# Running the sample tile's first feed-forward block inside that of the first prompt tile, eight-core encoder layer

**Trace summary.** One profiled execution on the slowest core, in us unless ns is written; L12 is line 12 of the kernel. 1 busy time (PEld: TensorE's weight loads), 2 busy tenths in 40 slices (PEclk: granted clock), 3 DMA queues, 4 the chain that ended last, 5 costly groups with the idle time before them and its releaser, 6 DMA issues.

```text
span 3841.8 us, 50824 instructions; the slowest of 8 cores (3788.0 to 3841.8 us)
## 1 busy us (share of the span) xinstructions
PE 3306.3 (86%) x17014; PEld 1538.6 (40%) x17326; DVE 1102.5 (29%) x2580; ACT 1016.3 (26%) x1638; POOL 521.9 (14%) x415
## 2 busy tenths in 40 slices
PE   0239976878989998999989998999899999999976
PEld 0124443344434443444444443444344444444433
DVE  0212223442323223322332322322332233223221
ACT  0012112422242125122432224212522243222320
POOL 1111000100031002200220022100320022001300
PEclk9759986789999999999999998899999999999988
DMA  9999999986524443444434452344344443444322
GB/s 158 152 199 198 200 208 197 148 218 189 185 78 140 140 143 121 133 147 147 139 121 143 137 181 72 120 144 147 121 133 148 143 152 110 145 143 158 96 92 103
DMA packets 244110, 562.27 MB, mean 146 GB/s; under 512 B 38944, under 2 KB 115088, under 8 KB 243856
## 3 DMA queue, kind: packets, MB, share of 16 engines
q1 hardware_dynamic: 140192, 472.97, 39.5%
q0 software_dynamic: 103664, 86.03, 15.7%
HBM read 593.61 MB, written 69.13 MB: 173 GB/s over the span
## 4 chain that ended last, share of the span: by engine, by line
PE 75%; issue 6%; DMA 5%; DVE 5%; ACT 4%; another core or an unknown queue 3%; POOL 1%; DVEq 0%; ACTq 0%; SPq 0%; POOLq 0%
PE ps L565 45%; PE ps L612 16%; PE ps L786 3%; PE ps L972 2%; PE ps L704 2%; DMA ring<-wsc 2%; PE ps L705 2%; PE ps L706 1%; ACT tmpB L488 1%; DMA wsc<-f1g 1%; DMA wsc<-f1d 1%; PE ps L725 1%; DMA wsc<-f1u 1%; ACT tmpB L527 1%
## 5 line engine op out<-in xcount | busy, mean ns | idle before, releaser
L565 PE MATMUL ps<-hT,ring 128*128 128x512 bf16 (+1 forms) x8532 | 1809.6, 372 | 183.1 <-DVE bufABC L600 62.3
L565 PEld LDWEIGHTS ps<-hT,ring 128*128 128x128 bf16 x8712 | 814.4, 102 | 1136.8 <-issue 331.6
L612 PE MATMUL ps<-ring,bufABC 128*128 128x512 bf16 (+1 forms) x2842 | 638.7, 383 | 35.6 <-DMA ring<-wsc 31.0
L598 ACT ACTIVATE sgt<-ps 128x512 f32<-128x512 f32 (+1 forms) x396 | 219.0, 554 | 1112.5 <-PE ps L565 860.6
L600 DVE TENSOR_TENSOR bufABC<-ps,sgt 128x512 bf16<-128x512 f32 (+1 forms) x396 | 250.2, 639 | 840.9 <-PE ps L565 719.3
L612 PEld LDWEIGHTS ps<-ring,bufABC 128*128 128x128 bf16 (+1 forms) x2904 | 285.5, 99 | 384.9 <-issue 52.7
L527 ACT ACTIVATE tmpB<-ps 128x1024 bf16<-128x1024 f32 (+1 forms) x99 | 101.4, 1024 | 1018.2 <-PE ps L612 646.4
L533 DVE TENSOR_TENSOR tmpA<-ps,gb 128x1024 f32<-128x1024 f32 (+1 forms) x51 | 62.3, 1221 | 732.5 <-PE ps L612 573.5
L540 POOL TENSOR_SCALAR tmpA<-tmpA,rstd 128x1024 f32<-128x1024 f32 x20 | 22.4, 1121 | 1697.2 <-DVE tmpA L533 1697.2
L708 ACT ACTIVATE PT<-ps 128x512 bf16<-128x512 f32 (+2 forms) x268 | 149.1, 572 | 133.8 <-PE ps L706 127.3
L510 PE MATMUL ps<-identb,hbuf 128*128 128x128 bf16 (+1 forms) x792 | 53.7, 230 | 109.2 <-ACT hbuf L496 109.0
(11 more groups left out here) (162 smaller groups left out, 2190.1 us busy)
## 6 DMA issues: line engine op xcount, KB each, us to landing
ring<-wsc SPq DMA_DIRECT2D x891, 512.0 KB, 4.0
xbuf<-xp POOLq DMA_DIRECT2D x8, 2048.0 KB, 10.7
yp<-xbuf POOLq DMA_DIRECT2D x32, 512.0 KB, 7.2
wsc<-win POOLq DMA_DIRECT2D x17, 512.0 KB, 68.5
wsc<-f1g POOLq DMA_DIRECT2D x11, 512.0 KB, 53.5
wsc<-f1u POOLq DMA_DIRECT2D x11, 512.0 KB, 58.9
wsc<-f1d POOLq DMA_DIRECT2D x11, 512.0 KB, 64.8
wsc<-f2g POOLq DMA_DIRECT2D x11, 512.0 KB, 63.1
```

What stands on the lines that cost most here:

```text
L565: ins = e.matmul(out=bank(b)[:, 0:NC], lhsT=ring[:, slot, kc * 256 + lc * 128:kc * 256 + (lc + 1) * 128], rhs=rhs_buf[:, kc, 0:NC], start= ...
L598: ACT.emit(lambda e, bg_=bg_, sp_=sp_: e.activation(out=sgt[:, sp_, 0:NC], in_=bank(bg_)[:, 0:NC], func=AF.Silu), reads=pcell(bg_), writes ...
L612: ins = e.matmul(out=bank(b)[:P, :], lhsT=act[:, 2 * j + lc, tt * 128:tt * 128 + P], rhs=ring[:, sd_, lc * 1024 + half * 512:lc * 1024 + ( ...
```

**Timings so far.**

| what | value |
|---|---|
| median of 2 runs | 3826.02 us |
| the profiled execution: time, span | 3843.29 us, 3841.8 us |
| TensorE busy | 3306.3 us (86%) |
| granted TensorE clock, mean of core 0 | 0.930 |
| mean DMA rate | 146 GB/s (562.27 MB) |
| F1 S: first matmul to last down matmul | 85.9 to 281.2 us |
| F1 P0 | 284.4 to 402.0 us |
| F1 P1 | 402.2 to 524.4 us |
| M S | 524.6 to 633.5 us |
| M P0, then F2 S | about 640 to 818, and 822 to 886 us |
| TensorE busy in 100 to 300 us | 71.15 of 200 us |
| granted clock in 150:200, 200:250, 250:300 us | 0.57, 0.53, 0.63 |
| DMA share in 100 to 800 us, by stretches of 50 us | 1.02 to 1.16; 0.48 from 900 us |
| last conversions: issue of the last `wo`, `f2d` piece | 505.6, 765.6 us |
| their median from issue to landing | 80.1, 51.8 us |

**Reference program.**

```python
def swiglu(x, w_gate, w_up, w_down):            # D_MODEL 1024, D_FF 2816
    return (jax.nn.silu(x @ w_gate) * (x @ w_up)) @ w_down

def layer_forward(x, mixer, norm_g, f1_g, f1_u, f1_d, w_in, ln_g, ln_b,
                  w_ba, w_bg, w_o, f2_g, f2_u, f2_d):
    x = x + 0.5 * rms_norm(swiglu(rms_norm(x, norm_g[0]), f1_g, f1_u, f1_d), norm_g[1])
    h = rms_norm(x, norm_g[2])
    q, k, v, u, gv, ga, gb = jnp.split(h @ w_in, SPLIT_POINTS, axis=-1)
    ...
    x = x + rms_norm(merged @ w_o, norm_g[3])
    x = x + 0.5 * rms_norm(swiglu(rms_norm(x, norm_g[4]), f2_g, f2_u, f2_d), norm_g[5])
    return x, state
# reference(): layer_forward is applied to x_prompt (8, 4096, 1024) and, with the same
# weights, to x_sample (16, 16, 1024), which attends to cached keys and values.
```

**Change tried.** Phase F1 S is taken from the schedule. The norm of S is made at the start behind that of P0, into a third buffer, and F1 P0 takes S along: in each gate/up step, behind the matmuls of P0, the same two pieces in the ring are multiplied with the 64 columns of S (banks 4 and 5), and the result goes to `PT`, a buffer of the attention. The down projection of S runs behind that of P0 and reads the eleven down pieces a second time.

```diff
-        hTs = [sb("hT0", ...), sb("hT1", ...)]
+        hTs = [sb("hT0", ...), sb("hT1", ...), sb("hTS", [128, 8, 64], BF16)]
...
-        def ffn(tl, f, gi_post, hi, hooks, early=None):
+        def ffn(tl, f, gi_post, hi, hooks, early=None, co=None):
...
+            if co is not None:
+                actS = PT[:].rearrange("p a b c d -> p (a b c d)")[:, 0:NFC * 64].rearrange("p (f t) -> p f t", f=NFC)
...
+                    if co is not None:
+                        fm_group(sg_, lc, hTs[2], 4, 64, coh)
+                        fm_group(su_, lc, hTs[2], 5, 64, coh)
+                        ACT.emit(lambda e: e.activation(out=stmp[:, 2 + sp_, 0:64], in_=bank(4)[:, 0:64], func=AF.Silu),
+                                 reads=pcell(4), writes=[("stmp", 2 + sp_)])
+                        DVE.emit(lambda e: e.tensor_tensor(out=actS[:, fc, :], in0=bank(5)[:, 0:64], in1=stmp[:, 2 + sp_, 0:64],
+                                                           op=ALU.mult), reads=pcell(5) + [("stmp", 2 + sp_)], writes=ptc)
...
             post_norm(tl, gi_post, 0.5, pool_x=(tl.use_pool and not (f == 1 and tl.t <= 1)))
+            if co is not None:
+                state["cur"] = PHASE_BASE["F%d" % f] + 22
+                for j in range(11):
+                    sd_ = next_piece("d%d" % f)
+                    for half in range(2):
+                        def fn2(e):
+                            ins = None
+                            for lc in range(2):
+                                ins = e.matmul(out=bank(half)[:64, :], lhsT=actS[:, 2 * j + lc, :],
+                                               rhs=ring[:, sd_, lc * 1024 + half * 512:lc * 1024 + (half + 1) * 512],
+                                               start=(j == 0 and lc == 0), stop=(j == 10 and lc == 1))
+                            return ins
+                        PE.emit(fn2, reads=[("ring", sd_)] + ptc, writes=pcell(half))
+                post_norm(co, gi_post, 0.5, pool_x=False)
...
-        sched = [("F1", S), ("F1", PT_[0])]
+        sched = [("F1", PT_[0])]
...
         prenorm_B(tl0, PRE_GI[ph0], 0)
+        prenorm_A1(S)
+        prenorm_A2(S)
+        prenorm_B(S, PRE_GI["F1"], 2)
...
-                ffn(tl, 1, 1, hi, hooks, early=(late_init if k == 0 else None))
+                ffn(tl, 1, 1, hi, hooks, early=(late_init if k == 0 else None), co=(S if k == 0 else None))
```

More of the change, by code:

```diff
@@ L231, in build_program @@
         xsb = sb("xsb", [64, D], F32)
-        hTs = [sb("hT0", [128, 8, TT], BF16), sb("hT1", [128, 8, TT], BF16)]
+        hTs = [sb("hT0", [128, 8, TT], BF16), sb("hT1", [128, 8, TT], BF16), sb("hTS", [128, 8, 64], BF16)]
         hbuf = sb("hbuf", [128, 4, D], BF16)
@@ L584, in ffn @@
             begin_phase("F%d" % f)
+            if co is not None:
+                actS = PT[:].rearrange("p a b c d -> p (a b c d)")[:, 0:NFC * 64].rearrange("p (f t) -> p f t", f=NFC)
+                ptc = [("PT", a_, b_) for a_ in range(2) for b_ in range(2)]
+                coh = hT_cells(co, 2)
             for j in range(11):
```

**Predicted.** DMA engines, saturated by the conversion in the first 525 us, were the bound; F1 P1 starting 57 us earlier, not all of it surviving, left 50 us less than 3826: 3776 us, 8 times in 10 within 3748 to 3812 us.

**After the run.** The edit saved 1.1% of the run time.

The ratio of the kernel with the change to the kernel before is 0.9894, with a 95% interval of 0.9845 to 0.9943: about 40 us of 3826 (0.0106 × 3826). The plain medians are 3807.05 us of eleven runs and 3838.42 us of ten; both sets hold disturbed runs, which the ratio leaves out. The execution that was profiled took 3789.4 us, with a span of 3787.9 us on its slowest core and a median span of 3771.8 and 3765.3 us on the two dies (before: 3819.4 and 3806.2 us).

The account below looks back on a forecast made before the run.

Parts of the forecast that it names:

- The joint steps: F1 P0 behind the late init: nine steps, 9 us each, to about 277 us, TensorE busy throughout at the high clock.
- The fear of a low clock: Joint steps: TensorE stays near granted 0.53 to 0.57, each takes 18 us instead of 9; time ends near 3850 us.
- The down steps of S: Behind P0's down steps: 25 us with about half the pieces in the ring, 4 us for the norm; P0's post norm hidden.
- The late init: Before the nine joint steps: start moves from 90 to about 112 us, end from 173 to near 195 us, 82 us long.
- The part of the gain that was not to survive: End of M S: last output piece lands near 560 us, so M S ends near 580 us instead of 633 us.
- a few us: F2 S, behind M S: it meets the tail of the conversion and loses a few us more.
- All later work: Everything behind F2 S: unchanged, so the sum stays 50 us less than 3826 us.

**Why the prediction was right, and which terms were off.**

**The outcome and its main cause.** The kernel became 1.06% faster (ratio 0.9894, 0.9845 to 0.9943), some 40 us, and the prediction had said 50 us; 3826 us times the ratio is 3785 us, inside its range. The main cause is that the sample tile no longer draws the gate and up pieces of F1 through the ring for itself. When only the order was changed, P0 first and then S with all its own loads, the ratio was 1.0011 (0.9999 to 1.0024), and F1 S took 90 us behind P0, 45 us of them waits for ring loads and for VectorE; with the pieces shared it takes 25 us for its down steps and norm, and 0.46 us in every 3.92 us of the joint steps. At the start of M S the order alone had brought 5 us and the change 43.5 us.

**The joint steps, forecast at 9 us each and at the high clock.** The mechanism was right and the size a little high: a dense one took 7.84 us, and the nine behind the late init 78.6 us together, 8.7 us each, where the forecast has 82 us. The 64-column matmuls were priced at 58 ns from a group at the very start of the kernel before; in the dense joint steps sixteen of them take 0.46 us, 29 ns each. The fear of a low clock did not come true: the granted clock was 1.00 in 228 to 260 us, and 0.89 over 200 to 300 us, where the kernel before had 0.58.

**The down steps of S, forecast at 25 us and 4 us more for the norm, with the post norm of P0 hidden behind them.** Right in kind, 4 us too high: F1 P1 began 25.1 us after P0's last down matmul, 22 us of down steps and 3 us of norm. F1 P1 itself became 6.2 us shorter, as the 6.0 us that TensorE waited for VectorE in it are gone. The prediction counts this gain without naming it: 57 us ahead of 524.6 us is 467.6 us, and it starts M S at 463 us.

**The late init, forecast to start 22 us later and to keep its length of 82 us, as it is a chain of waits for DMAs.** This is the step that failed. It started 23 us later on core 0 (27 us in the median of the cores), but it also became 28 us longer, 111 us instead of 83 us. The second of its two bias loads no longer runs beside conversions of gate and up pieces, but beside those of down pieces, and takes 49 us instead of 25 us. Two shifts bring them together on core 0: the load is issued at 158.8 us instead of 134.0 us, and the conversions of down pieces begin at 123.6 us instead of 136.9 us. This was shown, not argued: with other pieces converted at that time the load took 25.7 us; with the down pieces converted in rows of 256 columns it took 24 to 26 us, and in rows of 1024 columns, with the same DMAs otherwise, 43 to 55 us. Moving the late init ahead of all joint steps did not help (48.2 us for the load), since the conversions of down pieces had begun 21 us before the load there too, and the ratio stayed at 0.9897. F1 P1 therefore began 36 us earlier, and not 57 us.

**The part of the gain that was not to survive: the conversion of the output pieces was to hold the end of M S near 580 us.** This term was placed wrongly. The prediction let the last output piece land near 560 us. With the change it was issued for conversion at 464.1 us, 41 us earlier than in the kernel before, and these pieces landed 77 us behind their issue in the median, so near 541 us by that estimate. No ring load of M S waited for a conversion, and M S began 43.5 us earlier and ended 44.9 us earlier, at 588 us. Nor would 580 us have held it: when the late init was made short by another order of conversions, M S began at 460.0 us and ended at 569.0 us, and on three of the eight cores ring loads waited for an output piece, 10 us at the most. The bound itself is real. With the down pieces converted in rows of 256 columns, the last output piece was issued for conversion at 524.6 us, and M S, begun at 462.5 us, waited for all four and ended at 595 us.

The stronger bound lies further on, where the prediction gave it "a few us". In the same run with the other order of conversions the late init ended 24.5 us sooner and M P0 25 us sooner, but F2 S only 5 us. F2 S took 85 us behind M P0 instead of 65 us, and on core 0 TensorE waited 33.8 us for ring loads in 740 to 890 us instead of 19.3 us.

That 50 us came so near to 40 us is therefore in part luck: M S began 17 us later than forecast (480 and not 463 us), but had it begun there, only about 5 us more would have reached the end of F2 S, by that run. In the time itself the two kernels, 0.9872 (0.9830 to 0.9915) and 0.9894, can't be told apart.

**All later work, forecast as unchanged.** Right: from F2 S on, the distance between the two kernels is 41 us at the milestone and about 40 us in the ratio.

What stays open: why the ring loads of F2 S came late when it began earlier. Unconverted pieces are not the reason, since no ring load there waited for a conversion on any core. That the loads share the DMA engines with the last conversions fits the DMA share of 1.00, but no run separates it from other causes.

**What to carry to other kernels.**

In a stage that is bound by weight loads, a small tile costs its loads and not its matmuls: let it ride on a large tile's pieces, and count the loads that vanish. Filling TensorE's gaps by another order, with the same loads, brought 5 us at the start of M S and nothing in the time. A latency chain that the change pushes back (here a table setup over three DMAs) must be priced again at its new place, by what its DMAs then run beside. And before a front gain is carried to the end, look for how far behind the last conversion (or other background stream) each later phase runs: here F2 S began 55 us behind the issue of the last conversion, which is about what one took to land (51.8 us), so there was no slack left, and of the gains in front no more than 46 us (from 882 to 836 us) got past its end in any of these kernels.

**What the runs showed of the hardware.**

A load of 1 MB in rows of 512 bytes (16 x 128 x 128 values of fp32), on SyncE's queue, took 24 to 27 us from issue to landing while GpSimd's queue converted pieces in rows of 256 columns, and 43 to 55 us while it converted the same bytes in rows of 1024 columns, over the eight cores of each kernel. The DMA engines were saturated in both (on core 0 a share of 1.09 to 1.14, and of 0.98 to 1.02). The conversions in long rows also went faster: from the first issue to the last, those of the eleven down pieces took 92 us in whole rows and 110 us in cut rows, though part of this may be GpSimd's own work, as each issue takes it 0.5 us in whole rows and 1.1 us in cut rows. My reading is that short rows lose their part of the engines to the long rows of a neighbour. The Trainium skill, "DMA: Bandwidth & Descriptors", section "Queues, rings and completion order", says that each DMA engine goes round its queues packet by packet, a packet being a bundle of descriptors that is drained whole. If the bundles of a queue with short rows hold fewer bytes, which the page does not say, that queue gets fewer bytes at each turn. The landing times agree with this direction; no run here shows how the engine takes turns.

The 64-column matmuls took 29 ns each among the 512-column ones of a dense stretch at a granted clock of 1.00. At a granted clock of 0.51 a run of 88 took 4.85 us, 55 ns each (kernel before, 835 us). In these two rows the price goes with the granted clock. The first ones of the kernel before, at 86 us, took 58 ns though the profile gives them a clock of 1.00; that stays unexplained.
